# Up-projection by seven half-size products with a chained partial sum, in an unrolled feed-forward stage

**Trace summary.** How to read it: one execution, slowest core, us unless ns; L and a number is a source line. 1 busy time by engine, 2 the same in 40 slices (tenths; PEclk the granted TensorE clock), 3 DMA queues, 4 the chain that set the end, 5 groups by cost and what they waited for, 6 DMA issues and landing times. The chain is left out here.

```text
span 1508.5 us, 23936 instructions
## 1 busy us (share of the span) xinstructions
PE 1399.0 (93%) x8912; PEld 789.1 (52%) x8912; DVE 797.6 (53%) x1601; ACT 468.4 (31%) x761; POOL 276.9 (18%) x329
## 2 busy tenths in 40 slices
PE   2699999889999889899989999999999999999986
PEld 1355555445555434345446664466644666546642
DVE  8566766737556737585524543235432445314457
ACT  3312222137556721041114441034420343202322
POOL 6301100134243303222200110001000010100117
PEclk9999999989999988999999999999999999999998
DMA  7111101038578758530024221021210122101002
GB/s 231 42 29 47 38 30 33 12 87 147 109 145 163 141 119 272 185 123 11 4 61 141 60 66 43 0 71 54 83 42 0 55 70 83 42 0 43 15 15 104
DMA packets 183355, 113.66 MB, mean 75 GB/s; under 512 B 83199, under 2 KB 168143, under 8 KB 183015
## 3 DMA queue, kind: packets, MB, share of 16 engines
q1 hardware_dynamic: 183279, 112.65, 28.3%
HBM read 83.77 MB, written 10.15 MB: 62 GB/s over the span
## 5 line engine op out<-in xcount | busy, mean ns | idle before, releaser
L1790 PE MATMUL PS<-all_HT,all_WS 128*128 128x344 f16 x3168 | 465.5, 310 | 6.7 <-issue 4.9
L1790 PEld LDWEIGHTS PS<-all_HT,all_WS 128*128 128x128 f16 x3168 | 310.7, 98 | 162.1 <-issue 8.6
L1800 PE MATMUL PS<-all_WS,ffn_HG 128*128 128x512 f16 x608 | 182.3, 379 | 3.6 <-POOL ffn_HG L1951 1.9
L468 PE MATMUL PS<-all_WS,all_HT 128*128 128x512 f16 x768 | 173.5, 383 | 4.8 <-SPq L422 4.8
L1951 POOL TENSOR_TENSOR ffn_HG<-ffn_PRD,ffn_HG 128x1032 f32 (+1 forms) x22 | 47.2, 2146 | 653.8 <-ACT ffn_HG L1923 653.8
L1911 ACT ACTIVATE ffn_C<-PS,all_CW,all_CWS 128x1032 f32<-128x1032 f32 x44 | 53.0, 1205 | 359.0 <-PE PS L1790 359.0
L829 PE MATMUL PS<-all_WS,all_HT 128*128 128x384 f16 x768 | 134.0, 333 | 2.8 <-SPq L722 2.8
L468 PEld LDWEIGHTS PS<-all_WS,all_HT 128*128 128x128 f16 x768 | 75.8, 99 | 91.0 <-SPq L422 5.2
L1800 PE MATMUL PS<-ffn_WD,ffn_HG 128*128 128x512 f16 x304 | 115.2, 379 | 0.0
L829 PEld LDWEIGHTS PS<-all_WS,all_HT 128*128 128x128 f16 x768 | 73.9, 99 | 55.2 <-issue 4.4
L1800 PEld LDWEIGHTS PS<-all_WS,ffn_HG 128*128 (+1 forms) x608 | 59.5, 98 | 76.9 <-issue 6.0
(11 more groups left out here) (237 smaller groups left out, 1877.8 us busy)
## 6 DMA issues: line engine op xcount, KB each, us to landing
ffn_SU<-in_w_up SPq DMA_DIRECT2D x42, 512.0 KB, 5.0
ffn_SD<-in_w_down SPq DMA_DIRECT2D x22, 512.0 KB, 3.5
all_STG<-in_w_in SPq DMA_DIRECT2D x32, 256.0 KB, 3.4
all_STG<-in_w_in SPq DMA_DIRECT2D x32, 192.0 KB, 3.3
samples_KC<-in_cache_k_win SPq DMA_DIRECT2D x24, 256.0 KB, 4.3
all_HRES<-in_x_prompt SPq DMA_DIRECT2D x8, 512.0 KB, 8.2
out<-attention_QKV SPq DMA_DIRECT2D x64, 64.0 KB, 1.7
all_STG<-in_w_out SPq DMA_DIRECT2D x8, 512.0 KB, 4.4
```

The source lines that it names most:

```text
L468: mm = nc.tensor.matmul(Z(p, s)[:n], HT[:, a, k, s * P:s * P + n], WS[:, slot, b, k, :], start=(k == 0 and (a, b) == (0, 0)), stop=(k == K ...
L1790: mm = nc.tensor.matmul(U(x)[:, third], UW[:, u, a, k, x * P:(x + 1) * P], HT[:, b, k, third * T3:(third + 1) * T3], start=(k == 0 and (a, ...
L1800: mm = nc.tensor.matmul(DB[u][:rows, half], HG[:, a, l, ds(t * P, rows)], WD[b][:, l, half * 512:(half + 1) * 512], start=(l == 0 and (a, ...
```

**Old kernel.**

| | us |
|---|---|
| time, median of three (lowest to highest) | 1511.51 (1507.1 to 1512.18) |
| profiled execution: span | 1508.5 |
| TensorE matmuls busy | 1399.0 (93%) |
| VectorE busy | 797.6 (53%) |
| ScalarE busy | 468.4 (31%) |
| GpSimd busy | 276.9 (18%) |

**Task.**

```python
D_MODEL = 1024; SEQ = 1024; DEC_BATCH = 8; D_FF = 2816; CONV_W = 3; PLE_DIM = 256

def conv_ffn(h, prefix, w_up, conv_w, conv_b, w_down):
    T = h.shape[1]
    u = h @ w_up                                   # (T, 2 * D_FF)
    up = jnp.concatenate([prefix.astype(u.dtype), u], axis=1)
    c = conv_b + sum(conv_w[j] * up[:, j:j + T] for j in range(CONV_W))
    a, g = jnp.split(c, 2, axis=-1)
    return (a * jax.nn.gelu(g)) @ w_down, up[:, T:]

# in the layer
h1 = layer_norm(ALPHA * h + mix, ln1_g, ln1_b)
f, conv_state = conv_ffn(h1, prefix, w_up, conv_w, conv_b, w_down)
e = jax.nn.sigmoid(h1 @ w_ple_gate) * (p @ w_ple_proj)
h = layer_norm(ALPHA * h1 + f + e, ln2_g, ln2_b)
```

**Modification.** The up-projection of a chunk is taken as a 2 x 2 block product: the blocks of the weights are depth half by `a` or `g`, those of the activations depth half by half of the 1024 prompt rows. Seven products of 512 depth by 512 columns (the Winograd form of Strassen's scheme) replace eight. Four sums of weight blocks (`S1` to `S4`) are formed on GpSimd and split in each chunk; four sums of activation blocks (`T1` to `T4`) are formed once, in the mixer stage, and held in `MT`'s memory. Four of the products add up in one PSUM bank `X`; ScalarE copies that bank to `UC3` between them, and VectorE adds the other products to these copies. The convolution of the `g` half and part of the `a` half then reads `UC3`. The 8 sample rows get narrow matmuls of their own. The down-projection has three PSUM buffers in place of two, and the feed-forward loops are written out instruction by instruction. The lines below are the added ones, cut to the core; the loading, the sample sums, the order of the down tiles and the tail are left out.

```diff
+MT = sb(outer, "MT", [P, 2, KD, SEQ], F16)
+NU = 2 * 2 * 7 * 4 * P
+FLAT = WS[:].rearrange("p a b k n -> p (a b k n)")
+UW = FLAT[:, 0:NU].rearrange("p (u a s k n) -> p u a s k n", u=2, a=2, s=7, k=4)
+SDOWN = FLAT[:, NU:].bitcast(F32)
+SPARE = FLAT[:, NU // 2:NU // 2 + 8192].bitcast(F32).rearrange("p (h s n) -> p h s n", h=2, s=4)
+TH = MT[:].rearrange("p a k n -> p (a k n)").rearrange("p (a s k n) -> p a s k n", a=2, s=4, k=4)
...
+    def th(a, t):
+        return TH[:, a, :, :, ds((t - HALF) * P, P)].rearrange("p s k n -> p (s k) n")
...
+                if t > HALF:
+                    pe.wait_ge(t_diff, BASE + t - HALF)
...
+            def save(t):
+                act.wait_ge(wlo, BASE + SAVE_AFTER[t])
+                act.wait_ge(lo_ready, BASE + t + 1)
+                nc.scalar.activation(SAVE[t], TB.rearrange("p b n -> p (b n)"), ACT.Copy, scale=S_ACT).then_inc(saved, 1)
+            def t_high(t):
+                act.wait_ge(t_ready, BASE + t - HALF + 1)
+                nc.scalar.activation(th(0, t), TF.rearrange("p s (k n) -> p (s k) n", n=P), ACT.Copy).then_inc(t_hi, 1)
...
+            def diff(t):
+                pool.wait_ge(t_diff, BASE + t - HALF + 1)
+                nc.gpsimd.tensor_tensor(TF[:, 2], TF[:, 1], SAVE[t - HALF][:, 0:512], ALU.subtract)
+                nc.gpsimd.tensor_tensor(TF[:, 3], SAVE[t - HALF][:, 512:D], TF[:, 1], ALU.subtract).then_inc(t_ready, 1)
...
+            def diff(t):
+                dve.wait_ge(saved, BASE + HALF)
+                if t > HALF:
+                    dve.wait_ge(t_lo, BASE + t - HALF)
+                nc.vector.scalar_tensor_tensor(TF[:, 0], TB[:, 0], S_ACT, SAVE[t - HALF][:, 0:512], ALU.mult,
+                                               ALU.subtract).then_inc(t_half, 1)
+                dve.wait_ge(t_half, BASE + t - HALF + 1)
+                nc.vector.scalar_tensor_tensor(TF[:, 1], TB[:, 1], S_ACT, TF[:, 0], ALU.mult, ALU.subtract).then_inc(t_diff, 1)
+            def t_low(t):
+                dve.wait_ge(t_hi, BASE + t - HALF + 1)
+                nc.vector.tensor_tensor(th(1, t), TF.rearrange("p s (k n) -> p (s k) n", n=P), th(0, t),
+                                        ALU.subtract).then_inc(t_lo, 1)
...
+    A11, A12, A22, S1, S2, S3, S4, A21 = range(8)
+    T1, T2, T3, T4 = range(4)
+    DB = (PS[:, 6:8], PS[:, 0:2], PS[:, 3:5])
+    TILE_DB = (0, 1, 2, 0, 1, 2, 0, 2)
...
+            def part_product(out, u, s, rhs, ks=range(4), start=True, stop=True, more=False):
+                for k in ks:
+                    for a, b in PASSES:
+                        mm = nc.tensor.matmul(out, UW[:, u, a, s, k], rhs(b, k), start=(start and k == ks[0] and (a, b) == (0, 0)),
+                                              stop=(stop and k == ks[-1] and (a, b) == (1, 0)), skip_group_check=more)
+                return mm
+            def sample_up(u):
+                def parts(lhs, s, out, first, final):
+                    for r in range(2):
+                        for j in range(4):
+                            k = 2 * r + j // 2
+                            mm = nc.tensor.matmul(out(PS[32 * j:32 * j + 2 * NB, 6, 0:2 * P]), lhs[:, k].rearrange("p a n -> p (a n)"),
+                                                  UW[:, u, j % 2, s, k], start=(first and r == 0), stop=(final and r == 1))
+                parts(HTS, slice(A11, S1 + 1, S1 - A11), lambda o: o.rearrange("p (x n) -> p x n", x=2), True, False)
+                parts(HTS[:, 4:8], A12, lambda o: o[:, 0:P], False, False)
+                return parts(HTD, A22, lambda o: o[:, P:2 * P], False, True)
+            def up(c):
+                u, g = c % 2, group_of(c)
+                if c:
+                    pe.wait_ge(uw_lo, 2 * c)
+                if c >= 2:
+                    pe.wait_ge(a_done, c - 1)
+                if c % SLOTS < 2 and g:
+                    pe.wait_ge(added, NT * g)
+                part_product(X(c), u, A11, lambda b, k: HT[:, b, k, 0:HS]).then_inc(p1, 1)
+                if c >= 2:
+                    pe.wait_ge(c21_done, c - 1)
+                part_product(YB(c), u, S3, lambda b, k: TH[:, b, T3, k]).then_inc(p7, 1)
+                pe.wait_ge(snap_a, c + 1)
+                part_product(X(c), u, S2, lambda b, k: TH[:, b, T2, k], start=False, more=True).then_inc(p6, 1)
+                if c >= 2:
+                    pe.wait_ge(s_done, c - 1)
+                part_product(W(c), u, A12, lambda b, k: HT[:, b, 4 + k, 0:HS], ks=range(0, 2), stop=False)
+                pe.wait_ge(snap_b, c + 1)
+                part_product(X(c), u, S1, lambda b, k: TH[:, b, T1, k], start=False, more=True).then_inc(p5, 1)
+                part_product(W(c), u, A12, lambda b, k: HT[:, b, 4 + k, 0:HS], ks=range(2, 4), start=False).then_inc(p2, 1)
+                if g:
+                    pe.wait_ge(acc_done, g)
+                if c:
+                    pe.wait_ge(zp_ready, c)
+                sample_up(u).then_inc(s_parts, 1)
+                pe.wait_ge(snap_d, c + 1)
+                part_product(X(c), u, S4, lambda b, k: HT[:, b, 4 + k, HS:SEQ], start=False, more=True).then_inc(p3, 1)
+                pe.wait_ge(zp_ready, c + 1)
+                pe.wait_ge(c11_done, c + 1)
+                for x in range(2):
+                    mm = nc.tensor.matmul(W(c)[:, x * NB:(x + 1) * NB], ZP[:, x * P:(x + 1) * P], SUMS[:], start=True, stop=True)
+                mm.then_inc(s_sum, 1)
+                pe.wait_ge(c22_done, c + 1)
+                part_product(YB(c), u, A22, lambda b, k: TH[:, b, T4, k], start=False, more=True).then_inc(p4, 1)
...
+            def step(c, first, last):
+                g, ch = group_of(c), slice(c, c + 1)
+                ch_g = slice(c + NCH, c + NCH + 1)
+                more = c + 1 < NCH
+                if more:
+                    up_high(c + 1, False)
+                act.wait_ge(p1, c + 1)
+                if c:
+                    act.wait_ge(a_done, c)
+                nc.scalar.activation(UC3[:, 0], X(c), ACT.Copy).then_inc(snap_a, 1)
+                if more:
+                    up_high(c + 1, True)
+                if not first:
+                    gelu(c - 1)
+                act.wait_ge(p6, c + 1)
+                if c:
+                    act.wait_ge(g_done, c)
+                nc.scalar.activation(UC3[:, 1], X(c), ACT.Copy).then_inc(snap_b, 1)
+                if not first:
+                    high(c - 1)
+                act.wait_ge(d_in, 16 * (c + 1))
+                if g:
+                    act.wait_ge(parts_done, g)
+                nc.scalar.activation(WD[:, 0, c % SLOTS], SDOWN, ACT.Copy, scale=S_W).then_inc(d_hi, 1)
+                act.wait_ge(p5, c + 1)
+                nc.scalar.activation(UC3[:, 2], X(c), ACT.Copy).then_inc(snap_d, 1)
+                act.wait_ge(s_parts, c + 1)
+                nc.scalar.activation(ZP[:], PS[:, 6, 0:2 * P], ACT.Copy).then_inc(zp_ready, 1)
+                act.wait_ge(c11_done, c + 1)
+                if c:
+                    act.wait_ge(lo_ready, c)
+                nc.scalar.activation(C[:, 0, 0:HS], UC3[:, 0], ACT.Identity, scale=CWS[:, 2, ch], bias=CW[:, 3, ch])
+                act.wait_ge(p3, c + 1)
+                nc.scalar.activation(C[:, 0, HS:SEQ], X(c), ACT.Identity, scale=CWS[:, 2, ch], bias=CW[:, 3, ch]).then_inc(first_a, 1)
+                act.wait_ge(s_sum, c + 1)
+                nc.scalar.activation(C[:, 0, SEQ:T], W(c)[:, 0:NB], ACT.Identity, scale=CWS[:, 2, ch], bias=CW[:, 3, ch])
+                if c:
+                    act.wait_ge(prod_ready, c)
+                nc.scalar.activation(C[:, 1, SEQ:T], W(c)[:, NB:2 * NB], ACT.Identity, scale=CWS[:, 2, ch_g],
+                                     bias=CW[:, 3, ch_g]).then_inc(s_first, 1)
+                act.wait_ge(c21_done, c + 1)
+                act.wait_ge(c22_done, c + 1)
+                nc.scalar.activation(C[:, 1, 0:SEQ], UC3[:, 1:3].rearrange("p s n -> p (s n)"), ACT.Identity, scale=CWS[:, 2, ch_g],
+                                     bias=CW[:, 3, ch_g]).then_inc(first_g, 1)
+                if last:
+                    gelu(c)
+                    high(c)
...
+            def up_sums(c):
+                pool.wait_ge(f_in, 48 * c)
+                if c >= 2:
+                    pool.wait_ge(uw_lo, 2 * (c - 1))
+                nc.gpsimd.tensor_tensor(F[:, S1], F[:, A21], F[:, A22], ALU.add).then_inc(f_chain, 1)
+                nc.gpsimd.tensor_tensor(F[:, S3], F[:, A11], F[:, A21], ALU.subtract)
+                pool.wait_ge(f_chain, 2 * c - 1)
+                nc.gpsimd.tensor_tensor(F[:, S2], F[:, S1], F[:, A11], ALU.subtract).then_inc(f_chain, 1)
+                pool.wait_ge(f_chain, 2 * c)
+                nc.gpsimd.tensor_tensor(F[:, S4], F[:, A12], F[:, S2], ALU.subtract).then_inc(f_sums, 1)
...
+            def up_low(c, sums):
+                u, s = c % 2, slice(S1, S4 + 1) if sums else slice(A11, A22 + 1)
+                dve.wait_ge(f_hi, 2 * c if sums else 2 * c - 1)
```

(167 more changed lines are left out.)

402 lines of the change are left out of this document (158 added, 244 removed).

**Outcome.** Change in run time: +0.44%.

| | before | after |
|---|---|---|
| time, median, us | 1507.1 | 1515.23 |
| ratio to the kernel before (95% interval) | | 1.0044 (1.0030 to 1.0058) |
| profiled execution: span, us | 1508.5 | 1516.6 |
| TensorE / VectorE busy, us | 1399.0 / 797.6 | 1373.8 / 940.8 |
| ScalarE / GpSimd busy, us | 468.4 / 276.9 | 535.9 / 410.9 |

A forecast was written before the change was run, and what follows sets the result against it. The prediction took a VectorE and ScalarE ring of 20.3 us, not TensorE, to pace most up-projection chunks: 1511.5 - 19 saved + 6 for mixer and tail = 1498 us, range 1466 to 1522 us.

The forecast's parts named there:

- TensorE's saving: Up-projection chunk: 84 matmuls of 512 columns replace 144 of 344; about 19.6 us with sample matmuls, against 21.2 us.
- the 35 us that TensorE alone was to save: Up-projection: 22 chunks x 1.6 us, saved if TensorE alone set the pace.
- a ring of VectorE and ScalarE work: Up-projection chunk: VectorE's 15 us plus waits for ScalarE, 19 us bare, 20.3 us with hand-overs; saves 19 us in all.
- strongest way to slower: Up-projection: dearer hand-overs or GpSimd's weight sums slowing VectorE make 22 us a chunk, about 1535 us; slower in all 0.22.
- 0.9 us off each chunk: Up-projection: saving per chunk at a pace of 20.3 us, 22 x 0.9 us, 19 us in all.
- the 6 us set aside for it and the tail: Added cost: about 4 us more VectorE work per late mixer tile, that stage's end and the last group's longer tail.

**Why the prediction was wrong.**

The direction was wrong: 1498 us was forecast and 1515.23 us measured, a ratio of 1.0044 (1.0030 to 1.0058), inside the range of 1466 to 1522 us.

**TensorE's saving was read rightly.** The forecast was 84 matmuls of 512 columns and narrow sample matmuls in 19.6 us a chunk. In the kernel after, the first chunk of the second, third and fourth group, in which TensorE did not wait, took 19.1 us. With GpSimd's weight sums and product remainder cut to 8 columns, the chunks behind it took 19.5 us, the up-projection 438.4 us against 464.9 us before, and the kernel 1482.12 us (ratio 0.9815). So 26.5 of the 35 us that TensorE alone was to save were there.

**The pace-setter was named rightly and mis-sized.** The prediction said that a ring of VectorE and ScalarE work, a loop of waits gone round once a chunk, would pace all but the first chunk of each group, at 20.3 us, and the up-projection would gain 19 us. The ring was there: TensorE is not in it, and one turn of it took 21.66 us, against the 21.0 us of a chunk before. In the second and third group the chunks behind the first took 20.9 to 21.7 us. This is the step that failed: the 20.3 us held nothing for VectorE being blocked by GpSimd. Of that turn about 2.4 us were such blocking, 1.1 us in the remainder of the down weights and 1.3 us in two half taps (an estimate from their durations with GpSimd's work cut). Without it the turn would be near 19.3 us, so the rest of the ring was put about 1 us too long, and two errors partly cancelled.

**The main cause is GpSimd blocking VectorE.** The durations of the ring were taken from rows of the kernel before, in which VectorE mostly had no GpSimd work beside it. The change put four weight sums on GpSimd into each chunk and set the product's remainder next to VectorE's down-weight remainder. That instruction took 2.33 us in 18 chunks and 1.22 us in the four without GpSimd beside it; the half taps that read SBUF took 1.14 us on average against 0.75 us with GpSimd's work cut, while those that read PSUM stayed at 0.74 us. With that work cut the up-projection fell from 468.6 to 438.4 us and the time by 2.3 points (hundredths of the time before); with the remainder alone cut, the time fell by 1.1 points (1500.34 us). The prediction had this only as its strongest way to slower, by the weight sums and not the remainder, at 22 us a chunk and 1535 us in all. The total came out 20 us below that: the up-projection lost 3.7 us in place of 17.6 us, with chunks a little shorter than 22 us and first chunks of 19.1 us, and the mixer and the down stages together gave 1.0 us in place of costing 6 us.

The Trainium skill, page "SBUF — State Buffer", section "Who interferes with whom", states that a VectorE instruction with two SBUF inputs contends with a GpSimd instruction that reads SBUF, and that one with at most one SBUF input, outside the two-port modes, does not. The same page's section "Summary: rules for kernel authors" states that the second to issue then waits until the first finishes. The trace agrees on all three: the remainder took 2.33 us and ended 1.08 us after a GpSimd instruction that had started 0.90 us before it, where it takes 1.22 us alone, and each of the 18 PSUM taps that ran beside GpSimd took 0.74 us.

**What the waits pointed at was not the cause.** TensorE's idle of 28 us was ended by ScalarE's first copy of the partial sum. With that copy moved ahead of the copy of the next chunk's weights, the wait fell to 3.4 us and came back at later copies; the kernel took 1514.44 us (ratio 1.0037), no different.

**There was a second loop just below the first.** With the down-weight copy moved ahead, so that VectorE's remainder ran before GpSimd's, the kernel took 1504.09 us (ratio 0.9954), 0.9 points below the kernel after where 2.0 were expected: a loop through TensorE's partial sum, the taps and ScalarE's copies took 20.7 us. With both copies moved a chunk took 20.3 us and the kernel 1500.05 us (0.9942). With GpSimd's work cut it is this loop that was left, at 19.5 us.

**The first group missed by more than the others.** With 0.9 us off each chunk it was to take 123.5 us and took 135.9 us; the second and third missed by 5.0 and 5.6 us, the fourth by 0.5 us. Its first chunk took 26.2 us (23.9 us before): ScalarE waited 10.6 us for the next chunk's weights and 4.7 us for their sums. After three stalls of 2.0 to 2.2 us there, TensorE ran a product at half clock, but that cost little: in the kernel with GpSimd's remainder cut from the second group on, whose first group is the same, the clock did not fall after stalls of 1.97 and 2.40 us, and the group took 135.2 us. Why the chunks behind its first are slower than those of the other groups stays open.

**The mixer cost 3.3 us**, 130.5 against 127.2 us, of the 6 us set aside for it and the tail.

Mixer, up-projection and down stages together are 2.7 us longer. The spans of the two profiled executions differ by 8.1 us; the other 5.4 us lie ahead of the mixer, which began at 656.0 us before and at 661.4 us after. The chunk code plays no part there, and the same code began the mixer between 650.7 and 661.4 us in the profiles of the kernel after and of its five variants. Whether the change costs anything ahead of the mixer stays open.

**What to carry to other kernels.**

When a change moves work between engines, a row of the old profile gives a duration for the old neighbours: ask of each VectorE instruction with two SBUF inputs what GpSimd will do beside it. When the saving on the busiest engine is a few per cent of a period that other engines nearly fill, add up the loop of in-order waits through them, and look for the second loop behind it. The wait where the idle time appears names the place, not the cause: follow the chain of waits once round before moving anything.

**What the runs showed of the hardware.**

The blocking is close to complete: VectorE's 1.22 us instruction that started 0.90 us into a GpSimd one of 2.15 us ended 1.08 us after it. Short instructions lose most for their length: with both copies moved, VectorE's taps of 8 columns took 0.40 us on average in place of 0.23 us, single ones beside GpSimd's sums 1.17 us. It goes the other way too: GpSimd's sums of 512 columns took 1.27 us free and 1.6 us beside VectorE's taps that read SBUF.

TensorE's clock can fall after a short stall. Two windows of the first group of the kernel after; the number behind the five engines' busy times is the granted clock:

```profile
866.00:870.00 4.00, 2.01 (x10) 0.68 (x8) 2.73 (x6) 3.10 (x4) 0.00 (x0) 1.00 0.00 0
870.00:874.00 4.00, 3.96 (x11) 1.52 (x12) 4.00 (x3) 2.74 (x2) 0.00 (x0) 0.57 0.00 0
```

and the product that began there, in the timeline:

```profile
870.04 4.45 PE L1848 MATMUL PS<-all_MT,all_WS 128*128 128x512 f16 x12 [2.04 <-ACT ffn_UC L2015]
```

After 2.04 us of idle the product took 4.45 us in place of 2.75 us, most of it at 1.2 GHz. It was the same after stalls of 2.18 and 2.08 us in that group, but not always: with GpSimd's remainder cut from the second group on, a stall of 2.40 us in the first group left the granted clock at 1.00. From 1000 to 1400 us, with stalls of up to 1.85 us in a chunk, it was 1.00.
